# Gates by chunks, prompt and sample finished one after the other, and unscaled turned probabilities in a hybrid encoder layer

### What does this kernel compute?

```python
def encoder_layer(x, ...):                     # once for the prompt, once for the sample
    h = rmsnorm(x, norm1_g)
    q, k, v, f, ga, gf = jnp.split(h @ w_in, SPLITS, axis=-1)   # 512, 512, 512, 512, 1024, 1024 columns
    q, k = rmsnorm(q per head, q_norm_g), rmsnorm(k per head, k_norm_g)    # 8 heads of 64
    o_na = neighborhood_attention(q, k, v, rpb) @ w_na_out      # softmax over near positions
    o_f = fourier_mix(f) @ w_fourier                            # Re FFT2 by groups of 128 channels
    merged = jax.nn.sigmoid(ga) * o_na + jax.nn.sigmoid(gf) * o_f
    x = x + merged @ w_out
    h2 = rmsnorm(x, norm2_g)
    return x + expert_choice_ffn(h2, ...)

def expert_choice_ffn(h, w_router, w_gate_e, w_up_e, w_down_e):
    aff = softmax(h @ w_router)                # 16 experts
    gates, idx = lax.top_k(aff.T, cap)         # cap 128 for the prompt, 32 for the sample
    ye = (silu(h[idx] @ w_gate_e) * (h[idx] @ w_up_e)) @ w_down_e          # 2048 wide
    return zeros.at[idx].add(ye * gates)
```

### Which lines change?

- **Attention.** The probabilities are turned unscaled. The product with the values has its operands exchanged: the turned probabilities are the loaded weights, 64 columns of values move, and tokens come out on partitions. There DVE scales them (`normalise`, now after the product, both heads in one instruction) and PE turns the 128x128 result (`turned`). One reciprocal does for both heads.
- **Gates.** The loop over m with all chunks becomes 24 blocks q = 8c + m, unrolled: 16 blocks for the two chunks of the prompt, then 8 for the sample. A block is two gate sums and two branch sums. Branch sums are made in three passes of split operands. The weights of the gates and of the branches are loaded and split anew for each chunk: the high parts by ACT, the low parts by GpSimd. ACT and DVE split `onaT` and `ofT` for each chunk.
- **Order.** After the prompt's 16 blocks its eight tiles are projected. `w_out` is loaded in two halves, the first as soon as the prompt's last gate sum is done. Then come the sample's blocks, and between them the routing of the prompt: 2 or 3 rounds for each block. Then the sample's two tiles and the sample's routing, with 4 rounds on 256 columns. GpSimd clears `xg_s` ahead of the first expert splits.
- **Router.** The tokens are the loaded weights and the router's 16 columns move; the logits come out by tokens, so that they need not be turned.
- **Experts.** ACT makes the high part of the tokens before the bf16 copy instead of after it.

The four low parts stay ahead of the gather, and the clearing of `xg_s` has moved ahead of them. The core of the diff:

```diff
+            sp.wait_ge(m_gate, 4 * KT)
+            for n in range(4):
+                load_w_out(n)
+            sp.wait_ge(m_branch, 4 * KT)
+            for n in range(4, KT):
+                load_w_out(n)
...
+            def gate_low(q, u):
+                if q:
+                    pool.wait_ge(m_high, 2 * q + u - 1)
                 pool.tensor_tensor(w_low[u][:, :, :], m_raw[u][:, :, :], w_high[u][:, :, :].bitcast(F32),
                                    ALU.subtract).then_inc(m_split, 1)
...
+            def branch_low(q, u):
+                if q:
+                    pool.wait_ge(m_w_high, 2 * q + u - 1)
+                pool.tensor_tensor(m_w_lo[u][:, :, :], m_w[u][:, :, :], m_w_hi[u][:, :, :].bitcast(F32),
+                                   ALU.subtract).then_inc(m_w_split, 1)
...
+            pool.memset(xg_s[:, :], 0.0).then_inc(xs_cleared, 1)
             for v in range(LEAD):
                 low_part(pool, 0, v, first_units)
+            pool.wait_ge(xs_cleared, 1)
             pool.wait_ge(cols_ready, 1)
...
+            def sigmoid(q, u):
+                cn = CHUNKS[q // KT][1]
+                act.wait_ge(m_gate, 2 * q + u + 1)
+                if q >= 2:
+                    act.wait_ge(m_mul, 2 * (q - 2) + u + 1)
+                act.activation(sig[u][q % 2][:, 0:cn], bank(gate_bank(q, u), cn), ACT.Sigmoid).then_inc(m_sig, 1)
+
+            def gate_high(q, u):
+                act.wait_ge(m_raw_loaded[u], 16 * q + 16)
+                act.wait_ge(m_gate, 2 * (q - 1) + u + 1)
+                act.activation(w_high[u][:, :, :], m_raw[u][:, :, :], ACT.Copy).then_inc(m_high, 1)
+
+            def branch_high(q, u):
+                act.wait_ge(m_w_loaded[u], 16 * q + 16)
+                act.activation(m_w_hi[u][:, :, :], m_w[u][:, :, :], ACT.Copy).then_inc(m_w_high, 1)
...
-                act.activation(x_b[:, :, :], x_f[:, :, :], ACT.Copy)
                 act.activation(x_hl[:, :, 0, :], x_f[:, :, :], ACT.Copy).then_inc(x_hi_ready, 1)
+                act.activation(x_b[:, :, :], x_f[:, :, :], ACT.Copy).then_inc(x_b_ready, 1)
...
-                def normalise(j):
-                    nk, u = TILES[j // 2][1] * P, j % P_SLOTS
-                    dve.wait_ge(p_exp, hp * 20 + (j + 1))
-                    dve.reciprocal(row_rec[:, u:u + 1], row_sum[:, u:u + 1]).then_inc(p_rec, 1)
-                    dve.wait_ge(p_rec, hp * 20 + (j + 1))
-                    dve.tensor_scalar(p_sb[u][:, 0:nk], p_sb[u][:, 0:nk], row_rec[:, u:u + 1], None, ALU.mult)\
-                       .then_inc(p_ready, 1)
+                def reciprocals(t):
+                    u = 2 * t % P_SLOTS
+                    dve.wait_ge(p_exp, hp * 20 + (2 * t + 2))
+                    dve.reciprocal(row_rec[:, u:u + 2], row_sum[:, u:u + 2]).then_inc(p_rec, 1)
...
+                def normalise(t):
...
+                    dve.wait_ge(pv_done, hp * 20 + (2 * t + 2))
+                    if t >= 2:
+                        dve.wait_ge(o_turned, hp * NT + t)
+                    dve.tensor_tensor(o_rows[t % 2][:, :].rearrange("p (h n) -> p h n", n=DH),
+                                      bank(t % 2, P).rearrange("p (h n) -> p h n", n=DH),
+                                      row_rec[:, u:u + 2].rearrange("p (h o) -> p h o", o=1)
+                                      .broadcast_to([P, 2, DH]), ALU.mult).then_inc(o_scaled, 1)
...
                 for t in range(NT):
-                    if t >= 1:
-                        for j in (2 * t, 2 * t + 1):
-                            normalise(j)
+                    reciprocals(t)
                     for j in (2 * t + AHEAD, 2 * t + AHEAD + 1):
                         if j < 20:
                             add_bias(j)
                     if t >= 1:
-                        attended(t - 1)
+                        normalise(t - 1)
+                    if t >= 2:
+                        attended(t - 2)
+                normalise(NT - 1)
+                attended(NT - 2)
                 attended(NT - 1)
...
+            def merge(q):
+                c, m = q // KT, q % KT
+                cn = CHUNKS[c][1]
+                dve.wait_ge(m_sig, 2 * q + 1)
+                dve.wait_ge(m_branch, 2 * q + 1)
+                dve.tensor_tensor(mT[c][:, m, :], sig[0][q % 2][:, 0:cn], bank(branch_bank(q, 0), cn), ALU.mult)\
+                   .then_inc(m_mul, 1)
+                dve.wait_ge(m_sig, 2 * q + 2)
+                dve.wait_ge(m_branch, 2 * q + 2)
+                if q:
+                    dve.wait_ge(m_out, q)
+                dve.tensor_tensor(gated[:, 0:cn], sig[1][q % 2][:, 0:cn], bank(branch_bank(q, 1), cn), ALU.mult)\
+                   .then_inc(m_mul, 1)
+                dve.wait_ge(m_mul, 2 * q + 2)
+                dve.tensor_tensor(mT[c][:, m, :], gated[:, 0:cn], mT[c][:, m, :], ALU.add).then_inc(m_out, 1)
...
+            for n, more in enumerate((2, 3, 3, 3, 3, 2)):
+                rounds(aff_p, top_p, done, done + more, CAP_P)
+                done += more
+                merge(2 * KT + 1 + n)
...
                 def transposed(j):
-                    pe.wait_ge(p_ready, hp * 20 + (j + 1))
+                    pe.wait_ge(p_exp, hp * 20 + (j + 1))
...
-                    product(bank(t % 2, P, cols),
-                            [(v_tok[:, first + k, cols], pT[j % 4][:, k, :]) for k in range(blocks)])\
+                    product(bank(t % 2, DH, first=DH * hh),
+                            [(pT[j % 4][:, k, :], v_tok[:, first + k, cols]) for k in range(blocks)])\
                         .then_inc(pv_done, 1)
+
+                def turned(t):
+                    pe.wait_ge(o_scaled, hp * NT + (t + 1))
+                    pe.transpose(bank(t % 2, P, first=P), o_rows[t % 2][:, :], ident[:, :]).then_inc(o_turned, 1)
...
+            def gate_sums(q, u):
+                c = q // KT
+                pe.wait_ge(m_split, 2 * q + u + 1)
+                if q >= 2:
+                    pe.wait_ge(m_sig, 2 * (q - 2) + u + 1)
+                three_passes(bank(gate_bank(q, u), CHUNKS[c][1]), c, u).then_inc(m_gate, 1)
+
+            def branch_sums(q, u):
+                c = q // KT
+                pe.wait_ge(m_w_split, 2 * q + u + 1)
+                pe.wait_ge(part_split, 2 * c + u + 1)
+                free = q - (2 if q < 2 * KT else 1)
+                if free >= 0:
+                    pe.wait_ge(m_mul, 2 * free + u + 1)
+                high, low = branch_hi[c][u], branch_lo[c][u]
+                product(bank(branch_bank(q, u), CHUNKS[c][1]),
+                        [(m_w_hi[u][:, k, :], high[:, k, :]) for k in range(4)]
+                        + [(m_w_hi[u][:, k, :], low[:, k, :]) for k in range(4)]
+                        + [(m_w_lo[u][:, k, :], high[:, k, :]) for k in range(4)]).then_inc(m_branch, 1)
...
-                product(bank(4 + 2 * u, P, slice(0, EXPERTS)),
-                        [(wr_sb[:, k, :], h2T[u][:, k, :]) for k in range(KT)]).then_inc(o_log, 1)
...
+                product(bank(4 + 2 * u, EXPERTS),
+                        [(h2T[u][:, k, :], wr_sb[:, k, :]) for k in range(KT)]).then_inc(o_log, 1)
+
+            for q in range(2 * KT):
+                for u in range(2):
+                    gate_sums(q, u)
+                for u in range(2):
+                    branch_sums(q, u)
+            for t in range(PT_TILES):
+                project(t)
+                if t >= 2:
+                    route(t - 2)
+                if t >= 1:
+                    turn(t - 1)
+            q = 2 * KT
+            pe.wait_ge(o_x1, PT_TILES)
+            gate_sums(q, 0)
+            route(PT_TILES - 2)
+            turn(PT_TILES - 1)
+            gate_sums(q, 1)
+            route(PT_TILES - 1)
+            pe.wait_ge(o_logc, PT_TILES)
+            for u in range(2):
+                branch_sums(q, u)
...
+            pe.wait_ge(m_sig, 6 * KT)
+            for t in range(PT_TILES, NT):
+                project(t)
+            for t in range(PT_TILES, NT):
+                turn(t)
+                route(t)
```

More of the change, by code:

```diff
@@ L629, in _ @@
[L629 to L639 removed]
+            next_branches(2 * KT - 1)
@@ new lines, in rounds @@
+            def rounds(aff, top, first, last, cap):
+                for k in range(8 * first, 8 * last, 8):
+                    step(dve.max(top[0][:, k:k + 8], aff[:, :]))
+                    step(dve.max_index(top[1][:, k:k + 8], top[0][:, k:k + 8], aff[:, :]))
+                    if k + 8 < cap:
+                        step(dve.match_replace(aff[:, :], top[0][:, k:k + 8], aff[:, :], -1.0))
+                if 8 * last == cap:
+                    dve.wait_ge(r_dve, count[0])
+                    dve.tensor_copy(top[2][:, :], top[1][:, :]).then_inc(r_top, 1)
@@ new lines, in _ @@
+            for u in range(2):
+                split_low(0, u)
+            for q in range(2 * KT - 1):
+                if q == KT - 1:
+                    for u in range(2):
+                        split_low(1, u)
+                merge(q)
```

(47 more changed lines are left out.)

602 lines of the change are left out of this document (322 added, 280 removed).

### Where does the old version spend its time?

How to read it: one execution, slowest core, us unless ns; L and a number is a source line. 1 busy time by engine, 2 the same in 40 slices (tenths; PEclk the granted TensorE clock), 3 DMA queues, 4 the chain that set the end, 5 groups by cost and what they waited for, 6 DMA issues and landing times.

```text
span 2470.1 us, 43215 instructions
## 1 busy us (share of the span) xinstructions
PE 2331.5 (94%) x17474; PEld 2049.0 (83%) x17474; DVE 1540.7 (62%) x2055; ACT 1275.2 (52%) x1829; POOL 353.1 (14%) x234
## 2 busy tenths in 40 slices
PE   7999999999999895499999999999999999999997
PEld 6886667677777684499999999999999999999996
DVE  5434443210101435688888888888888888888884
ACT  5024454200000211377777777677777777777773
POOL 1122212112110002102102111110210210110110
PEclk9999999999999997699999999999999999999998
DMA  8210111010110633489889889889889988988882
GB/s 207 45 42 23 30 30 37 11 47 25 39 37 8 230 113 118 146 295 300 290 295 317 286 299 298 285 291 318 291 293 311 294 290 295 318 287 297 293 287 76
DMA packets 348015, 481.43 MB, mean 195 GB/s; under 512 B 31634, under 2 KB 204329, under 8 KB 347856
## 3 DMA queue, kind: packets, MB, share of 16 engines
q1 hardware_dynamic: 340288, 453.74, 54.5%
q0 software_dynamic: 7568, 25.44, 5.0%
HBM read 453.78 MB, written 25.36 MB: 194 GB/s over the span
## 4 chain that ended last, share of the span: by engine, by line
PE 86%; DVE 7%; ACT 3%; issue 2%; DMA 0%; POOL 0%; DVEq 0%; SPq 0%; POOLq 0%
PE ps L1783 33%; PE ps L1477 26%; PE ps L1786 15%; PE ps L1701 5%; ACT w_hi L974 2%; PE ps L1504 2%; DVE w_lo L505 2%; PE ps L1635 1%; PE ps L1821 1%; DVE p_sb L1209 1%; PE ps L1773 1%; PE ps L1774 1%; PE ps L1822 1%; DVE onaT L1221 1%; DVE top_i L1360 0%
## 5 line engine op out<-in xcount | busy, mean ns | idle before, releaser
L505 DVE TENSOR_TENSOR w_lo<-raw,w_hi 128x2048 bf16<-128x2048 f32 x380 | 867.3, 2285 | 157.6 <-ACT w_hi L974 157.2
L1783 PE MATMUL ps<-x_hl,w_hi 128*128 128x320 f32 x4096 | 728.7, 320 | 4.6 <-issue 4.6
L974 ACT ACTIVATE w_hi<-raw 128x2048 fp32r<-128x2048 f32 x384 | 731.8, 1906 | 0.2
L1783 PEld LDWEIGHTS ps<-x_hl,w_hi 128*128 128x128 f32 x4096 | 606.6, 189 | 5.4 <-issue 5.0
L1786 PE MATMUL ps<-x_b,w_lo 128*128 128x160 bf16 x4096 | 373.0, 234 | 0.0
L1783 PE MATMUL ps<-act_hl,w_hi 128*128 128x320 f32 x2048 | 339.9, 316 | 0.0
L1786 PEld LDWEIGHTS ps<-x_b,w_lo 128*128 128x128 bf16 x4096 | 271.4, 98 | 52.6 <-issue 0.4
L1783 PEld LDWEIGHTS ps<-act_hl,w_hi 128*128 128x128 f32 x2048 | 301.5, 188 | 1.4
L993 ACT ACTIVATE lows<-ps 128x320 f32<-128x320 f32 x256 | 112.3, 438 | 204.2 <-PE ps L1786 204.2
L817 POOL DMA_INDIRECT y_out<-ye_p,idx_scatter x16 | 82.8, 5174 | 784.1 <-DVE ye_s L1438 784.1
L947 ACT ACTIVATE sig<-ps 128x512 f32<-128x512 f32 (+1 forms) x48 | 25.3, 526 | 316.5 <-PE ps L1477 316.5
(11 more groups left out here) (212 smaller groups left out, 2527.0 us busy)
## 6 DMA issues: line engine op xcount, KB each, us to landing
raw<-in_w_g SPq DMA_DIRECT2D x64, 2048.0 KB, 9.5
raw<-in_w_u SPq DMA_DIRECT2D x64, 2048.0 KB, 10.0
raw<-in_w_d SPq DMA_DIRECT2D x64, 2048.0 KB, 10.4
m_raw<-in_w_in SPq DMA_DIRECT2D x16, 512.0 KB, 4.8
h_raw<-in_w_in SPq DMA_DIRECT2D x12, 512.0 KB, 4.1
x_in<-in_x SPq DMA_DIRECT2D x10, 512.0 KB, 4.3
x_res<-in_x SPq DMA_DIRECT2D x10, 512.0 KB, 4.1
y_out<-x SPq DMA_DIRECT2D x10, 512.0 KB, 2.9
```

What stands on the lines that cost most here:

```text
L505: engine.tensor_tensor(unit(w_lo, v), raw_half(v), unit(w_hi, v).bitcast(F32), ALU.subtract)\
L974: act.activation(unit(w_hi, w), raw_half(w), ACT.Copy).then_inc(hi_ready, 1)
L1783: pe.matmul(out, unit(w_hi, v)[:, k, cols], hl[:, k, :, :].rearrange("p a n -> p (a n)"), start=k == 0, stop=False)
```

### How long did it take before?

| what | value |
|---|---|
| median of the runs | 2471.89 us |
| the profiled execution's own time | 2471.89 us |
| its span | 2470.1 us |
| PE busy | 2331.5 us (94%) |
| DVE busy | 1540.7 us (62%) |
| ACT busy | 1275.2 us (52%) |
| POOL busy | 353.1 us (14%) |
| chain that ended last | PE 86%, DVE 7%, ACT 3%, issue 2% |

### What was expected?

PE bound gates and experts, a DVE-PE chain of waits the attention, DVE rounds and the gather the routing. Attention -29 and first gate sum to first expert product -55.3 gave 2471.9 - 84.3 = 2387.6 us, range 2364 to 2417.

### Did it help?

The kernel now needs 2.3% less time.

The changed kernel takes 2415.69 us (median, 2413.89 to 2416.0, four runs) where the kernel before takes 2471.59 beside it: a ratio of 0.9769 (0.9755 to 0.9784), some 56 us less. The forecast was 2387.6 us, 84 us less. The direction held. The range (2364 to 2417) held by 1.3 us, the forecast's own band (2380 to 2397) did not, and a third of the forecast gain did not come. The profiled execution took 2415.46 us with a span of 2413.6.

A forecast was written before the change was run, and what follows sets the result against it.

The forecast's parts named there:

- Attention: Tile loops of four head pairs: step falls from 3.21 to 2.45 us, 7.25 us saved per pair, 29 us in four.
- What is late next is ACT ... then PE: Attention: once scaling leaves the chain of waits, ACT's 2.17 us busy per step sets a full tile's 2.45 us.
- Rival 1: Attention product: loads of 128 columns are slow, 1.28 us instead of 0.83, PE's step about 2.85; 2408 us, chance 0.15.
- if ACT ran with no gap: Upper bound of the attention gain: steps at ACT's 2.17 instead of 3.21 us, 34 us in all.
- the ring: Attention's circular wait: DVE writes out, scales next probabilities, PE turns and multiplies, DVE writes out; 3.21 us a step before.
- Gates and branches: Gate and branch sums: 16.4 us per prompt block, 8.64 per sample block on PE, 331.2 against 358.4 us.
- The sample's blocks: Seven sample blocks set by their weight chain: 9.3 us each, 0.7 of it stall; 66.2 us with small transposes.
- Rival 2: Sample's blocks take 11.5 us or more by their weight chain: +15 us, 2403 us; chance 0.17.
- The rounds: Prompt's routing on DVE between sample blocks: with merges 8.0 us per block, under 9.3, so they cost nothing.
- Prompt's projection: Eight prompt tiles after the blocks: 2.1 us start, 10.89 per tile, shorter router product; 102.4 us, bounds 99 and 107.
- First block of the sample and tail: First block 15.5 us; tail to first expert product 71.0 us, with GpSimd's splits late ahead of the gather.
- Experts: Expert stage: its 24 units are left alone by the change, so its 1446 us carry over unchanged.

### Why was the prediction right and where it was wrong?

**Attention: wrong, 18.4 of the 27.8 us.** The step that failed is "What is late next is ACT ... then PE": the forecast took 2.45 us from ACT's 2.17 and never added up PE's own step, though its row had PE busy for 2.99 of the 3.21 us. Even with its own price of 0.83 us for the product, scores, turns, product and the turn of the rows come to 0.85 + 0.80 + 0.83 + 0.12 = 2.60. With 1.29 measured, PE needs 3.05. The price itself was the second error: it came from loads in front of 16 rows, and the forecast had said that these differ. The durations of single loads before the change (min, median and max in ns) show that the rows are not the difference:

```profile
L1744 PEld LDWEIGHTS ps<-ident,logT x10: 135/136/138, 962.4 to 962.9; 16*128 16x128 f32 x10
L1635 PEld LDWEIGHTS ps<-ident,p_sb x208: 137/140/145, 188.5 to 448.9; 128*128 128x128 f32 x104
L1477 PEld LDWEIGHTS ps<-pos_t,f_mix x128: 186/192/192, 64.4 to 136.7; 128*128 128x128 f32 x128
```

The first two are transposes, with 16 rows and with 128, and their loads take the same; the third is a product, as `v_tok,pT` is after the change, with 192 ns too. So a transpose's price was taken for a product's. Loads overlap, so that one starts every 69 or every 107 ns. Rival 1 had the mechanism right and its size nearly (1.28 us). It took the step at 2.85, because it stood on the same 2.45, and so it gave 2408, the nearest of the cases. The rule of the Trainium skill (TensorE: Matmul & The Clock Gate, LDWEIGHTS), 107 ns for a load of 128 columns, agrees for these products at a granted clock of 1.00: 1.29 / 12 is 107 ns here, and the router's 16 loads take 1.69 us, 106 ns each. For the ten transposes it does not, at 69 ns. The rival deserved more than 0.15. The part "if ACT ran with no gap" was never near: in the run without scaling, with the ring and the exchange both gone, PE still needs 2.73.

**Gates and branches: right.** 16.34 us a block for 16.4; taking the passes away costs 26 us, and a plain float32 branch sum is dearer by 0.81 us where the earlier trace rows gives 0.71.

**The sample's blocks: the size right, the mechanism in part.** 9.28 us a block on average for 9.3. The waits of PE in these blocks (us in total, times, longest):

```profile
PE ps L1680 <- POOL w_low L843: 2.6, 2, 1.3
```

The forecast had a stall of 0.7 us in each of seven blocks. Two blocks wait and take 10.15 us each, behind gate weights that landed in 5.99 and 5.83 us instead of 4.8; three take 8.73, and the first and the last, with small products of the routing in them, 9.06 and 9.44. That the sum agrees is in part luck. Rival 2 did not come.

**The rounds: right.** They hide: at most 1.9 us between the blocks, 37 when late.

**Prompt's projection: nearly right.** Its first slices begin at once (the first half of `w_out` was asked for 5.4 us earlier), but the second half lands 6.25 us after the last branch sum (this window moves 388 GB/s, DMA share 0.99). The router's product fell to 1.69 us, by the same 107 ns. The forecast's text has 1.1 + 0.35 = 1.45 us for it, its sum has 1.35, a slip of 0.5 us in five; against that sum the five cost 1.7 of the 2.3 us.

**First block of the sample and tail: the mechanism right, the sizes off by 3.5 and 6.6 us.** In the tail, 2.8 us stand before the exponent (38.8 us for 36): the last two router products take 2.68 and 3.61 us instead of 1.69 each, at a granted clock of 0.62 (919 to 925 us) and 0.50 (925.19 to 928.79). The low parts end at +60.2 for +57.6. Then come 4.1 us in the gather: 7.81 instead of 3.75 us beside an expert load. The load starts 0.8 us ahead of the gather's first part (951.09 and 951.93), where 24 us lay between the two before the change (986.13 and 1010.16), because the routing stood between them. The rest was as forecast: the columns were ready early (938.3 us without the 3.85 us cast), GpSimd's low parts were late, and 17 us could be had by moving them. The 3.5 us of the first block were not tested; its windows show a clock of 0.91 and 1.3 us without PE.

**Experts: right**, 1445.3 us.

### What carries over to other kernels?

When a ring of waits is the bound, add up first what each engine needs for a step without it; the largest sum is the new step, and whatever the change adds to that engine counts in full. Then ask whether the ring is work or order: here one operation issued a tile earlier was worth 25 us, and the exchange of operands that also opened the ring 9 to 12. A price for an instruction is best read from rows of the same kind of instruction: here a transpose's load did not stand for a product's. Between VectorE and GpSimd, work from SBUF to SBUF on either is a wait for the other: look for a tiny instruction with a long time, and order the two with a semaphore.

### What did the runs show of the hardware?

- VectorE and GpSimd can keep each other out completely, not by sharing. Index copy 0.19 and 8.71 us; tokens' split 1.49 and 10.84 us; cast of 32x16 elements 0.15 and 3.85 us; scaling of 128x384 elements 0.42 and 2.32 us. In each the long time ends with, or at the next gap in, the other engine's work from SBUF. Meanwhile the instructions of VectorE's rounds (0.40 to 0.42 us each) ran beside GpSimd's low parts without loss. The Trainium skill (SBUF — State Buffer, Who interferes with whom) says that a VectorE instruction with two SBUF inputs contends with a GpSimd instruction that reads SBUF, and that beside VectorE's two-port modes, which copies, casts and scalings can enter, whoever issues first has the shared pair of ports for the whole instruction and the other one "fully blocks". The traces agree, and show the full block for instructions with two SBUF inputs too (8.71 and 10.84 us). The forecast had weighed this only as a slower GpSimd.
- In products of float32 with 128 loaded columns an instruction starts every 104 to 107 ns at a granted clock of 1.00, whether 16 or 64 columns move, and every 225 ns at 0.50 (sixteen in 3.60 us). Twelve with 64 loaded and 128 moved columns take 1.07 us, 89 ns each. A single load of 128 columns is recorded with 192 ns in such a product and with 136 to 140 in a transpose, for 16 rows as for 128.
- With 16 moved columns instead of 64, the granted clock in the last 12 us of the four pairs was 0.78, 0.57, 0.75 and 0.97, with 64 it was 0.98, 1.00, 0.98 and 1.00, and the kernel took 11 us longer with a PE busy for 10.4 to 11.3 of each 12 us. The edit changes the columns moved, and with them the values that later products see; what the chip makes of it is not shown.
- The second part of the gather (32 rows) lands after 3.75 us where the expert load starts later and after 7.81 us beside it.
